# Second-norm sums of squares of token tiles 0 and 1 placed later in TensorE's list of a fused encoder kernel

### What is the reference?

```python
def rmsnorm(x, g):
    xf = x.astype(jnp.float32)
    y = xf * lax.rsqrt(jnp.mean(xf * xf, axis=-1, keepdims=True) + RMS_EPS)
    return (y * g.astype(jnp.float32)).astype(x.dtype)

def reference(...):                       # x: (8, 2048, 1024), DEPTH = 4
    for i in range(DEPTH):
        g = norm_g[i]
        h = rmsnorm(x, g[0])
        if i % 2 == 0:
            mix = attn_shortconv_mixer(h, ...)   # ... concat([attn_out, conv_out]) @ w_out
        else:
            mix = pool_mixer(h, ...)
        x = x + rmsnorm(mix, g[1])               # first norm behind the mixer: sum "s1"
        y = conv_ffn(rmsnorm(x, g[2]), ...)      # second norm: sum "s2"
        x = x + rmsnorm(y, g[3])
```

### What was edited?

The list of fill items keeps all its items. In both attention layers `s2` of tile 0, which stood before the last output block of tile 1, now stands behind three output blocks of tile 2; `s2` of tile 1, which stood before the last output block of tile 2, now stands behind it.

```diff
     out += [("o", 0, d) for d in range(8)] + [("o", 1, 0), ("s1", 0)] + [("o", 1, d) for d in range(1, 7)]
-    out += [("s2", 0), ("o", 1, 7), ("o", 2, 0), ("s1", 1)] + [("o", 2, d) for d in range(1, 7)]
-    out += [("s2", 1), ("o", 2, 7)]
+    out += [("o", 1, 7), ("o", 2, 0), ("s1", 1), ("o", 2, 1), ("o", 2, 2), ("s2", 0)]
+    out += [("o", 2, d) for d in range(3, 8)] + [("s2", 1)]
     return out
```

### Where does the old version spend its time?

The page is one execution under the profiler, slowest core; times in us unless marked ns, Lnnn a source line. Parts: engine busy times, 40 slices in busy tenths (PEclk is TensorE's granted clock), DMA queues, the critical chain, the costliest instruction groups (busy, mean ns, idle before and its releaser), DMA issues.

```text
span 3032.7 us, 44060 instructions; the slowest of 8 cores (3019.4 to 3032.7 us)
## 1 busy us (share of the span) xinstructions
PE 2849.6 (94%) x18520; PEld 1602.7 (53%) x18520; DVE 1909.9 (63%) x2431; ACT 1694.1 (56%) x2209; POOL 1320.7 (44%) x1184
## 2 busy tenths in 40 slices
PE   4999988999999999999978999899999999999998
PEld 1333323666665665666633333256666666566665
DVE  4556655838678584847554565767484867858283
ACT  3677775536555555545446777745455655554343
POOL 4302364617455362525252124575362744635152
PEclk8999999999999999999999999999999999999999
DMA  6211323667566564666612022247574655657685
GB/s 164 44 18 32 63 35 63 107 110 114 96 100 111 87 113 80 109 112 105 114 40 49 11 53 49 42 77 123 98 121 84 113 92 100 109 95 143 108 147 104
DMA packets 74742, 268.12 MB, mean 88 GB/s; under 512 B 7984, under 2 KB 9136, under 8 KB 74544
## 3 DMA queue, kind: packets, MB, share of 16 engines
q0 software_dynamic: 61632, 241.20, 47.6%
q1 hardware_dynamic: 12912, 24.10, 2.6%
HBM read 498.05 MB, written 8.39 MB: 167 GB/s over the span
## 4 chain that ended last, share of the span: by engine, by line
PE 69%; DVE 18%; ACT 6%; POOL 3%; DMA 2%; issue 2%; SPq 0%; DVEq 0%; ACTq 0%; POOLq 0%
PE ps L253 69%; DVE tmp L267 8%; DVE hT L267 3%; DVE at L267 2%; ACT tmp L258 1%; ACT pt L259 1%; DMA xT<-xT 1%; DMA w<-w_up 1%; POOL xT L263 1%; POOL at L263 1%; ACT L259 1%; ACT ps L259 1%; DVE ev L267 1%; ACT ps L258 1%; DVE hf L279 1%
## 5 line engine op out<-in xcount | busy, mean ns | idle before, releaser
L253 PE MATMUL ps<-hT,w 128*128 128x344 bf16 (+3 forms) x9536 | 1537.0, 319 | 40.3 <-DVE tmp L267 10.5
L253 PEld LDWEIGHTS ps<-hT,w 128*128 128x128 bf16 x9536 | 916.3, 98 | 627.6 <-issue 54.9
L267 DVE SCALAR_TENSOR_TENSOR tmp<-ps,prm,tmp 128x682 f32<-128x682 f32 (+4 forms) x1056 | 968.4, 927 | 372.7 <-ACT tmp L258 352.7
L258 ACT ACTIVATE tmp<-ps,prm 128x682 f32<-128x682 f32 (+4 forms) x528 | 436.8, 830 | 603.9 <-PE ps L253 598.5
L253 PE MATMUL ps<-act,w 128*128 128x340 bf16 (+7 forms) x4048 | 624.3, 310 | 19.2 <-DVE act L267 14.9
L259 ACT ACTIVATE pt<-ps,cst 128x1024 bf16<-128x1024 f32 x512 | 539.5, 1112 | 167.7 <-PE ps L253 167.6
L253 PEld LDWEIGHTS ps<-act,w 128*128 128x128 bf16 x4048 | 395.6, 98 | 223.4 <-DVE act L267 16.9
L263 POOL TENSOR_TENSOR act<-tmp,tmp 128x682 bf16<-128x682 f32 (+4 forms) x252 | 413.5, 1641 | 171.0 <-ACT tmp L258 169.5
L299 POOL DMA_DIRECT2D w<-w_up x264 | 152.4, 577 | 438.8 <-PE ps L253 397.2
L258 ACT ACTIVATE sqa<-ps 128x340 bf16<-128x340 f32 (+5 forms) x176 | 80.1, 455 | 355.0 <-PE ps L253 354.9
L258 ACT ACTIVATE tmp<-tmp 128x682 f32<-128x682 f32 (+4 forms) x264 | 201.9, 765 | 27.6 <-DVE tmp L267 27.3
(11 more groups left out here) (122 smaller groups left out, 2327.3 us busy)
## 6 DMA issues: line engine op xcount, KB each, us to landing
w<-w_up POOLq DMA_DIRECT2D x264, 512.0 KB, 5.7
w<-w_dn POOLq DMA_DIRECT2D x92, 704.0 KB, 7.2
w<-w_out POOLq DMA_DIRECT2D x32, 512.0 KB, 5.3
w<-w_in POOLq DMA_DIRECT2D x22, 512.0 KB, 6.6
xT<-xT SPq DMA_DIRECT2D x3, 2048.0 KB, 10.1
cos<-cosT SPq DMA_DIRECT2D x13, 256.0 KB, 3.3
wp<-w_pool POOLq DMA_DIRECT2D x6, 512.0 KB, 6.0
wlate<-w_dn POOLq DMA_DIRECT2D x4, 704.0 KB, 13.9
```

The costliest lines, as they stand in the source:

```text
L253: return self.ride(self.e.matmul(out, lhsT, rhs, start=start, stop=stop), last)
L258: return self.ride(self.e.activation(out=out, in_=in_, func=func, scale=scale), last)
L267: return self.ride(self.e.scalar_tensor_tensor(out=out, in0=in0, scalar=scalar, in1=in1, op0=op0, op1=op1), last)
```

### What were the times without the change?

| | |
|---|---|
| time, median of 3 | 3033.02 us (3032.07 to 3347.43) |
| profiled execution, own time | 3034.28 us |
| its span (slowest core, core 7) | 3032.7 us; cores 3019.4 to 3032.7 |
| TensorE busy | 2849.6 us, 94% |
| VectorE busy | 1909.9 us, 63% |
| ScalarE busy | 1694.1 us, 56% |
| GpSimd busy | 1320.7 us, 44% |
| mean granted TensorE clock, core 7 | 0.977 |
| 128x1024 exponentials of the attention (ScalarE) | x512, mean 1112 ns |
| matmuls of squares against ones, from hT | x336, 84.1 us |

### Did it help?

Change in run time: +0.28%.

The time after is 3043.21 us (median of 14 runs, 3035.29 to 3441.2) against 3037.28 us for the kernel before (14 runs, 3030.98 to 3455.37). Some runs of every kernel here are several per cent longer at a lower granted clock on some cores, so every ratio in this document is taken over the other runs. That ratio is 1.0028 with a 95% interval of 1.0016 to 1.0040: slower by 8.5 us (3037 x 0.0028), between 4.9 and 12.1 us. The forecast was 3025 us, 8 us faster.

The account below looks back on a forecast made before the run. TensorE was taken to set the pace while the attention loops have fill work, ScalarE's exponentials where the list is paused or empty. Gain 12.1 - 2.6 - 1.5 = 8 us gave 3025 us, between 3017 and 3033 us.

Parts of the forecast that it names:

- TensorE's waits for GpSimd's squares: At s2 of tile 0, TensorE idles 6.3 us in the first attention layer and 3.2 us in the second; all goes.
- the clock's share: After those waits TensorE runs at about half rate; three score-matmul groups lose 1.3 us a layer, 2.6 us in all, regained.
- ScalarE's root of tile 1's sum: s2 of tile 1 comes last, so its root falls where ScalarE sets the pace: 1.3 us a layer, 2.6 us lost.
- fill work moved behind loop 200: Leaves more loops to ScalarE's pace ahead of loop 200 and fills loops waiting for ScalarE later; counted as equal.
- the term for VectorE: VectorE scales tile 0's blocks nearer its evictions of tile 2 and the attention: 1 to 2 us lost over both layers.
- The rest of the sum: Over both attention layers, 12.1 us of waits and clock regained, less 2.6 us for ScalarE's root.
- The way to the other side: Second layer's s1 of tile 1 waits for GpSimd; VectorE's scaling delays copies 2 us in three 16-loop blocks per layer; near 3036 us.

### Why was the prediction wrong?

The main cause of the outcome: in both attention layers the change makes VectorE scale tile 0 while GpSimd adds and squares tile 1, and here the two did not run side by side. One scaling, about 0.75 us by itself, was held for 9.3 us in the first attention layer and 10.3 us in the second; the copies that free TensorE's PSUM banks stand behind it in VectorE's list, and TensorE stood still for 6.6 and 11.4 us. With the scalings put 16 loops later, all work kept, both waits were gone and the kernel took 0.9962 (0.9946 to 0.9978) of the time before; with GpSimd's instructions on tile 1 cut to 8 columns and every instruction left in its place, seven scalings took 5.50 us instead of 15.94 and the ratio was 0.9950 (0.9926 to 0.9974). So both the meeting of the two engines and its price are shown.

Point by point:

- That TensorE's waits for GpSimd's squares, 6.3 and 3.2 us, would go: right. No core shows one after.
- That the clock's share would come back with them, 2.6 us over both layers: it did not in the kernel after. The mean granted clock of the eight cores from 380 to 480 us, in the first layer, was about 0.96 both before and after. From 1880 to 1980 us, in the second, it fell from 0.98 to 0.94. After the new wait in the second layer four score matmuls again took 1.04 us against 0.61 us later. On core 5 the clock granted from 1948 to 1951 us was 0.50, the lower of TensorE's two levels, 1.2 GHz, and from 1953 to 1956 us 1.00, which is 2.4 GHz; ahead of the fall TensorE had stood still for 11.4 us. With the scalings 16 loops later the same two stretches showed 1.00 and 0.98, so that the share came back in the first layer and, by this measure, not in the second.
- That ScalarE's root of tile 1's sum costs 1.3 us a layer, and that fill work moved behind loop 200 (the matmuls put between the attention's loops) makes no difference otherwise: near enough. TensorE's waits for ScalarE went from 5.3 to 6.0 us and from 3.7 to 4.7 us, 1.7 us instead of 2.6. With the sum of tile 1 alone moved the loops of core 5 grew by only 0.3 and 0.2 us.
- The step that failed: "VectorE scales tile 0's blocks nearer to its evictions of tile 2 and of the attention, which I put at 1 to 2 us over both layers." It is the term for VectorE, taken into the sum as 1.5 us. No row stood behind it, and it left out what GpSimd would be doing at that time. The new waits for VectorE's copies measured 6.6 and 11.4 us, 18 us on most cores and 17.7 us in the mean of the eight. Against them stand 8.9 us of waits for GpSimd removed (mean of the eight; the prediction's 9.5 us was read from one core). The waits for ScalarE grew by 1.7 us, and three short waits for VectorE's copies shrank or went, 2.9 to 2.0, 1.3 to 0 and 1.1 to 0 us. That makes 17.7 - 8.9 + 1.7 - 3.3 = 7.2 us, where the loops grew by 7.0 us in the mean of the cores and the measured loss is 8.5 us (4.9 to 12.1).
- The rest of the sum: without the term for VectorE it gives 9.5 us of gain, and with the scalings out of GpSimd's way 11.5 us (6.7 to 16.4) was measured. The size agrees. Not every part of it does: the clock gave back nothing that shows in the second layer, and the 3.3 us of short waits for VectorE were not in the sum.
- The way to the other side named VectorE's displaced scaling, but as six delays of about 2 us at the attention's blocks, and ended near 3036 us. What happened was one long delay in each layer, and its cause, GpSimd, was not in it. GpSimd was asked only whether its squares would be ready, not what else would be running on it when VectorE's work came.

The warning could be read before the change. VectorE's timeline of the kernel before (core 7) has these two lines in the second attention layer. Both show an instruction with two inputs in SBUF, the on-chip memory, which takes 0.69 us where GpSimd is idle (the one at 1967.29 us):

```profile
1898.06 6.55 DVE L267 SCALAR_TENSOR_TENSOR qT<-num,den 128x512 bf16<-128x512 f32 x1
...
1949.23 4.20 DVE L267 SCALAR_TENSOR_TENSOR qT<-num,den 128x512 bf16<-128x512 f32 x1
```

During the first, GpSimd was adding and squaring tile 0; during the second, it squared the last two blocks of tile 1 and an output block. TensorE shows no wait for VectorE at either place: it needed neither their result nor a copy behind them at once. Moved work takes such a length to a place where something stands behind it.

The Trainium skill, SBUF — State Buffer, section "Who interferes with whom", says that a VectorE instruction with two SBUF inputs contends with a GpSimd instruction that reads SBUF, as its second input comes through a read interface that both share. The Trainium skill, SBUF — State Buffer, section "Summary: rules for kernel authors", says that of such a pair the second one to issue fully blocks until the first finishes. The trace agrees that such an instruction is blocked (9.34 us instead of about 0.75 us). It differs in how long: the held one did not start with the end of the GpSimd instruction at work, but waited through a series of eight of them, 435.53 to 444.22 us. What decides between taking turns and waiting out the series is open; no run here was made for it.

### What carries over to other kernels?

When work is moved in one engine's list, follow what it sets off on the other engines to its new time, and look at what runs there at that time: in this kernel, a VectorE instruction with two SBUF inputs and a run of GpSimd instructions should not meet where a PSUM copy stands behind the former. A maximum far above the median in a group's durations, or more busy time with the same count of instructions, was the sign of it here (9335 against 744 ns, and 15.8 us more of VectorE). A move that loses may need only its follow-up moved too: here that turned 8.5 us of loss into 11.5 us of gain.

### What did the runs show of the hardware?

- One VectorE instruction of 128x512 with two SBUF inputs was held 9.3 us while GpSimd ran eight instructions of 1.03 to 1.26 us back to back, and 10.3 us while it ran nine; those kept their usual length. The lengths are the same on all eight cores to 0.02 us, and the held instruction ended 0.55 us after the last of the series. Just before, at 430 to 434 us, the two engines took turns, and both were slower: GpSimd's additions took 1.71 us and its squares 1.49 us instead of 1.25 and 1.03, and each scaling about 1.6 us (3.20 us for two). With GpSimd's instructions cut to 8 columns they were the ones to wait, about 0.70 us each where they take 0.20 us alone.
- All sixteen of these long holds in the kernel after (two on each core) began while GpSimd was issuing a DMA between two of its instructions. That is not needed for a hold: the one of 6.55 us in the kernel before began during an addition. Nor does a hold always last to the end of the series: the one of 4.20 us there ended while GpSimd went on squaring, and the square behind it took 1.50 us instead of 1.03. Which of these makes the difference was not tested.
- VectorE's copies from PSUM and its reciprocals with one SBUF input were not held: with the scalings 16 loops later they ran within GpSimd's series at 0.68 and 0.85 us each, as elsewhere. That kernel, VectorE and then GpSimd (core 4):

```profile
441.20 0.69 DVE L279 COPY den<-ps 128x512 f32<-128x512 f32 x1 [3.51 <-PE ps L253]
441.81 0.68 DVE L279 COPY num<-ps 128x512 f32<-128x512 f32 x1
...
443.00 2.56 DVE L287 RECIPROCAL den<-den 128x128 f32<-128x128 f32 x3
```

```profile
440.48 1.26 POOL L263 TENSOR_TENSOR xT<-xT,evh 128x512 f32<-128x512 f32 x1
441.71 2.03 POOL L263 TENSOR_TENSOR hT<-xT 128x512 bf16<-128x512 f32 x2
443.70 1.03 POOL L263 TENSOR_TENSOR sq<-at 128x512 bf16<-128x512 f32 x1
```
